# Fewer warm-up matmuls ahead of the first product, and no 128-byte rounding of one SBUF offset

### What is the reference?

```python
def rmsnorm(x, g):
    xf = x.astype(jnp.float32)
    y = xf * lax.rsqrt(jnp.mean(xf * xf, axis=-1, keepdims=True) + EPS)
    return (y * g.astype(jnp.float32)).astype(x.dtype)

# first block
hn = rmsnorm(h, g_mix[l])
proj = hn @ w_in[l]
rq, rk, rv, rg, fq, fk, fv, ff = jnp.split(proj, splits, axis=-1)
...
h = h + jnp.concatenate([ret, fox], axis=-1) @ w_out[l]
h = h + memory_cross_attention(rmsnorm(h, g_xattn[l]), mem, ...)
hn = rmsnorm(h, g_ffn[l])
h = h + (jax.nn.silu(hn @ w_gate[l]) * (hn @ w_up[l])) @ w_down[l]
```

### What does the change do?

The running SBUF offset is no longer rounded up to a multiple of 128 bytes ahead of rstd. By the sizes of the tiles, rstd, tmp, the region and the tail then lie 64 bytes lower, at 64 bytes past a multiple of 128. Other offsets stay. And TensorE issues 6 warm-up products instead of 13. Each is a fp32 product of 128x128 by 128x256 and is two passes, hence two matmul records, in the trace.

```diff
         ada_sum = sb("ada_sum", [P, 2])
         warm = sb("warm", [P, 1])
         convp = [sb(f"convp{i}", [P, 8]) for i in range(2)]
-        at[0] = -(-at[0] // 128) * 128
         rstd = sb("rstd", [P, T])
         tmp_at = at[0]
         tmp = [sb(f"tmp{i}", [P, T]) for i in range(4)]
...
             pe.wait_ge(par_in, 16)
-            for _ in range(13):
+            for _ in range(6):
                 nc.tensor.matmul(att[2][:, 0:COLS], par[:, 0:P], par[:, 0:COLS], start=True, stop=True)
             pe.wait_ge(pair_free, 1)
             slab_fm(0, 0, ready=lambda k: pe.wait_ge(n["lo"], 3 * (k // 2 + 1))).then_inc(slab_done, 1)
```

### What did one profiled run look like?

One profiled execution on the slowest core, in us unless ns is written; L12 is line 12 of the kernel. 1 busy time (PEld: TensorE's weight loads), 2 busy tenths in 40 slices (PEclk: granted clock), 3 DMA queues, 4 the chain that ended last, 5 costly groups with the idle time before them and its releaser, 6 DMA issues.

```text
span 1398.1 us, 17303 instructions
## 1 busy us (share of the span) xinstructions
PE 1361.8 (97%) x6544; PEld 1095.2 (78%) x6544; DVE 660.2 (47%) x973; ACT 619.4 (44%) x861; POOL 613.9 (44%) x448
## 2 busy tenths in 40 slices
PE   9999999999989999999999999988999999999999
PEld 7877955788876888888888887854878888888887
DVE  5434938355433444344343316588255555554111
ACT  5555228553444443434442123587245545554111
POOL 3444320374430456555564543411325555556453
PEclk9999999999999999999999999999999999999999
DMA  7222212142220244344436433200312222323422
GB/s 267 91 90 94 87 41 81 61 173 99 91 90 1 91 144 141 135 159 141 150 135 260 177 135 105 91 31 30 121 61 90 90 90 92 118 90 135 175 96 90
DMA packets 29055, 155.23 MB, mean 111 GB/s; under 512 B 3024, under 2 KB 4176, under 8 KB 14800
## 3 DMA queue, kind: packets, MB, share of 16 engines
q1 hardware_dynamic: 29008, 154.57, 31.5%
HBM read 152.46 MB, written 2.10 MB: 111 GB/s over the span
## 4 chain that ended last, share of the span: by engine, by line
issue 39%; PE 30%; POOL 26%; DVE 4%; DMA 0%; POOLq 0%; ACT 0%; SPq 0%
POOL wlo L388 26%; PE lin L1368 10%; PE lin L1370 10%; PE lin L1369 10%; DVE small L1026 1%; DVE expd L1037 1%; DMA raw<-w_slabs 0%; PE lin L1571 0%; DVE xl L906 0%; DVE win L1245 0%; DVE small L1030 0%; POOLq L397 0%; DVE wlo L914 0%; PE att L1433 0%; PE att L1439 0%
## 5 line engine op out<-in xcount | busy, mean ns | idle before, releaser
L388 POOL TENSOR_TENSOR wlo<-raw,whi 128x512 fp32r<-128x512 f32 x444 | 613.7, 1413 | 768.8 <-ACT whi L415 508.2
L1368 PE MATMUL lin<-xh,whi 128*128 128x512 f32 x1072 | 420.6, 392 | 4.0 <-POOL wlo L388 3.5
L1370 PE MATMUL lin<-xh,wlo 128*128 128x512 f32 x1072 | 417.6, 390 | 0.0
L1369 PE MATMUL lin<-xl,whi 128*128 128x512 f32 x1072 | 417.4, 389 | 0.0
L415 ACT ACTIVATE whi<-raw 128x2048 fp32r<-128x2048 f32 x66 | 126.6, 1918 | 266.7 <-PE lin L1370 260.4
L1368 PEld LDWEIGHTS lin<-xh,whi 128*128 128x128 f32 x1072 | 201.3, 188 | 52.5 <-issue 5.9
L1370 PEld LDWEIGHTS lin<-xh,wlo 128*128 128x128 f32 x1072 | 201.3, 188 | 42.1
L1369 PEld LDWEIGHTS lin<-xl,whi 128*128 128x128 f32 x1072 | 201.3, 188 | 41.4 <-issue 0.5
L1368 PE MATMUL lin<-fh,whi 128*128 128x512 f32 x352 | 137.1, 390 | 0.0
L1370 PE MATMUL lin<-fh,wlo 128*128 128x512 f32 x352 | 137.0, 389 | 0.0
L1369 PE MATMUL lin<-fl,whi 128*128 128x512 f32 x352 | 137.0, 389 | 0.0
(11 more groups left out here) (320 smaller groups left out, 1925.5 us busy)
## 6 DMA issues: line engine op xcount, KB each, us to landing
raw<-w_slabs SPq DMA_DIRECT2D x111, 1024.0 KB, 4.8
adar<-ada SPq DMA_DIRECT2D x48, 512.0 KB, 5.5
h<-x_t SPq DMA_DIRECT2D x4, 512.0 KB, 6.4
decay<-decay SPq DMA_DIRECT2D x4, 512.0 KB, 7.9
out_t<-h SPq DMA_DIRECT2D x3, 512.0 KB, 8.2
raw<-w_slabs SPq DMA_DIRECT2D x4, 256.0 KB, 7.0
rope<-rope SPq DMA_DIRECT2D x2, 512.0 KB, 7.3
memx<-mem_t SPq DMA_DIRECT2D x1, 1024.0 KB, 5.9
```

The lines of the kernel that those rows point to most:

```text
L388: return nc.gpsimd.tensor_tensor(wlo[s][:, ks, :], raw[s][:, ks, :], f(whi[s][:, ks, :]), ALU.subtract)
L1368: nc.tensor.matmul(out, whi_, xhi_, start=first, stop=False)
L1369: nc.tensor.matmul(out, whi_, xlo_, start=False, stop=False)
L1370: return nc.tensor.matmul(out, wlo_, xhi_, start=False, stop=last)
```

### What were the times without the change?

| | |
|---|---|
| time, median of 3 (lowest to highest) | 1399.88 us (1397.17 to 1399.9) |
| profiled execution, its time | 1399.9 us |
| profiled execution, its span | 1398.1 us |
| TensorE matmul busy | 1361.8 us, 97% |
| VectorE, ScalarE, GpSimd busy | 660.2, 619.4, 613.9 us |
| mean DMA rate | 111 GB/s |
| granted TensorE clock, mean | 0.994 |

### What was predicted before the run?

Where the change acts, TensorE was taken as bound by arrival and splitting of the first activations and weights. Queue -0.1 us, addresses 0, slow-clock chance about half a microsecond, on 1399.88 us, gave 1400.4 us; range 1397.4 to 1403.2 us.

### Faster or slower?

The edit cost 0.73% of the run time.

The changed kernel takes 1408.22 us (median; 1407.1 to 1413.73), against 1399.83 us for the kernel before on the same chip. The ratio is 1.0073, with a 95% interval of 1.0057 to 1.0087: it is slower by about 0.7%, or roughly 10 us by the ratio. The profiled execution took 1408.38 us and spans 1406.6 us, 8.5 us more than the span before.

The account below looks back on a forecast made before the run.

Parts of the forecast that it names:

- the price of zero for the addresses: rstd, tmp, the region and the tail 64 bytes lower, off their 128-byte boundary: priced at 0 us.
- The step on the queue: Front of the kernel: thirteen warm-ups delay the first real product at most 0.14 us; removing seven counted as -0.1 us.
- The step on the clock: Front: six warm-ups end at 6.9 us, TensorE idles 3.0 us; chance of a slow clock priced about half a microsecond.
- The likeliest case: Front: TensorE stays at 2.4 GHz over the 3.0 us gap; front unchanged or 0.1 us earlier.
- strongest way to the slow side: Front: clock falls in the new gap; 6.8 us at half clock lose 3.4 us, time 1403.3 us.

### Why was the prediction wrong?

**The main cause.** The loss comes from the removed rounding, not from the warm-ups. With the rounding alone removed the kernel took 1408.27 us against 1399.26 us (ratio 1.0064, 1.0041 to 1.0086); with the warm-ups alone cut to six it took 1399.59 us (1.0006, 0.9994 to 1.0017); both together took 1408.22 us against 1399.83 us. The rounding kept the tiles of the feed-forward's hidden activations (fh and fl, their high and low parts) and of the attention outputs (xah, xal) at the same address modulo 128 as the weight buffers (whi and wlo, high and low parts). Without it they differ by 64 bytes, and each 128x512 product in fp32r on them holds TensorE for 233.3 ns instead of 226.7 ns (a down projection of 525 product intervals took 122.50 us instead of 119.00 us). TensorE is busy 97% of the span, and no wait absorbed the loss: the first down projection began 3.39 us and ended 6.89 us later than before, the second 4.99 and 8.45 us, and the span grew by 8.5 us.

**The step that failed: the price of zero for the addresses.** The prediction held that moving these tiles by 64 bytes costs nothing. It argued that two fp32 products of 128x512, one streaming a tile at 64 bytes past a boundary and one a tile on it, took 593 and 592 ns. Those rows are right and stayed right after the change (592 and 592 ns). They were read for the wrong kind of product. About three quarters of the span is fp32r products of 512 columns that take 389 ns (4656 of them, 226.7 ns apart), and the two fp32 products are longer by some 200 ns and show no such cost, although by the tile sizes one had its weights and its moving tile at the same address modulo 128 and the other 64 bytes apart. Nor does the address of one tile answer the question. The prediction held the address of the moving tile to be the only variable; runs showed that it is the difference between two. What the change cost by this term was about 9 us and not zero.

In this table xh and xl are the normed activations, and wffh holds the weights of the forget gate, which lie in the region behind rstd with fl.

| xh, xl | whi, wlo | fl, wffh | time, us | xl by whi | fl by whi | xl by wffh |
|---|---|---|---|---|---|---|
| 0 | 0 | 0 (before) | 1399.26 | 389 ns | 389 ns | 389 ns |
| 0 | 0 | 64 (rounding removed alone) | 1408.27 | 389 ns | 394 ns | 394 ns |
| 64 | 64 | 0 (front tiles moved) | 1410.22 | 389 ns | 394 ns | 394 ns |
| 0 | 64 | 0 (weight buffers moved) | 1423.97 | 394 ns | 396 ns | 389 ns |
| 64 | 64 | 64 (everything moved) | 1399.21 | 389 ns | 389 ns | 389 ns |

The first three columns are start addresses modulo 128 bytes, worked out from the tile sizes; the last three are median durations of 512-column products. The slow cells are those where moving tile and weight tile differ, whichever of them is on the boundary, and the last row, with everything 64 bytes off, is as fast as the kernel before (ratio 0.9995, 0.9981 to 1.0009, against 1399.62 us for the kernel before on the same chip). Only differences of 0 and 64 bytes were run. The 24 products of the forget gate are a weaker case than the last column says: with wffh and wffl 64 bytes off, xl by wffh took 394 ns but xh by wffh 392 and xh by wffl 388, together 229.0 ns from start to start.

**The size.** In the trace of the changed kernel the two down projections take 3.50 and 3.46 us more and the two projections that stream xah 1.09 and 1.25 us more, together 9.3 us. The 384 products of 128x256 on the memory tiles went the other way, 1.0 us less. The front cost 1.65 us more in these two traces, and shorter stretches at half clock behind two norms gave back 1.9 us (6.89 to 6.01 us and 6.04 to 5.01 us later). These and some tenths elsewhere make the 8.5 us between the spans.

**The step on the queue held for the two traces compared, not in general.** The prediction said that warm-ups held the first real product back by at most 0.14 us in the trace before, and that removing seven could give no more. In the trace after, that product started at 10.20 us instead of 10.08 us, since its inputs came 0.11 us later. But in the run without the rounding and with thirteen warm-ups the inputs were ready at 9.59 us and the product started at 10.90 us, and with the front tiles moved at 9.39 and 11.68 us. There the warm-ups held it back by 1.3 and 2.3 us.

**The step on the clock missed, at small cost.** The likeliest case had the six warm-ups end at 6.9 us and TensorE keep 2.4 GHz over the 3 us gap behind them. They ended at 7.73 us, since eight of the twelve passes and not six came at the slow pace, and the clock was not kept: the granted clock was 0.50 from 10.2 to 13.4 us after 2.5 us of idle time and products started 0.43 us apart instead of 0.23; in the run with only the warm-ups cut it was 0.50 from 10 to 12 us, after 1.9 us of idle time. By the Trainium skill, page "TensorE: Matmul & The Clock Gate", section "Wait — 56ns, not 53.3ns?", a stream of 512 columns runs 426.7 ns apart at 1.2 GHz; these starts agree. The prediction had named this fall as its strongest way to the slow side, at up to 3.4 us. The trace shows 1.65 us lost by 21 us, and over repeated runs six warm-ups cost -0.8 to +2.4 us (95% interval). What it did not see is that thirteen are no sure thing: in five kernels with 13 warm-ups they lasted 7.30, 7.49, 7.68, 8.15 and 8.92 us, and the first real product started anywhere from 10.08 to 11.68 us. The kernel before was profiled at the short end of that, by luck, so the traces compared make the warm-ups look dearer than they are.

**The forecast as a whole.** No change was forecast at 1400.4 us (its own terms add up to 1400.3), and slower by 0.7% was measured. The range up to 1403.2 us allowed for a slow clock but for nothing from the addresses.

### What carries over to other kernels?

Where TensorE is the limit and almost every matmul loads its own weights, as here, try the same start address modulo 128 bytes for weight tiles and moving tiles; here a difference of 64 bytes cost 3% on each 512-column fp32r product on the weight buffers, and a common offset of 64 cost nothing. Products of 256 columns gained a little from the difference, so the shape that carries the time decides. One 64-byte tile added to the allocation ahead of a big buffer can do this silently, so when all durations of one tile's products move by a few ns, look at addresses. A price for an operand's address should be read from rows of the same type, shape and pairing as the products that carry the time, and a cost per product that is too small to notice is to be multiplied by their number (here 1440) before it is dropped.

### What did the runs show of the hardware?

- Split fp32r products, each with its own 128x128 weight load: 512 columns on the weight buffers start 226.7 ns apart when both tiles agree modulo 128 bytes, 233.3 ns when they differ by 64. The 24 products on the forget gate's weights came to 229.0 ns when they differed. The Trainium skill, page "TensorE: Matmul & The Clock Gate", section "Step-by-step: what each phase is for", says that TensorE has two independent SBUF read ports and that "loading the next tile's weights doesn't steal SBUF read bandwidth from the running matmul". The measurement qualifies that: the relative address of the two tiles changes the rate. That the two reads meet somewhere is a guess; no run here shows where, nor whether the product's own weight load or the next one's is the one that counts.
- The sign depends on the shape. Products of 256 columns that stream memh went from a median of 283 ns to 276 ns in the changed kernel and in the run with the front tiles moved, to 281 ns with the rounding removed alone and with the weight buffers moved, and back to 283 ns when all were moved together. Why the shorter product gains is open.
- The clock column of the profile reads 1.00 in the first microseconds, while warm-up passes start 0.43 us apart and later 0.21 to 0.22 us apart. In that stretch the starts tell the clock and the column does not.
